# Pooling mixer under the feed-forward: half the pooled work placed behind the gate's last product, last norm one phase later, 20 early chunks of 22

## What was changed

Places in the chain move, no arithmetic does. EARLY goes from 17 to 20. Pieces of the pooled work on DVE and POOL go from places 20.8 to 21.95 to places 22.05 and later. The eight linear maps go from places 22.3, 22.8, ... to 22.85, 23.15, 23.65, ..., the third norm from 26.3 to 26.8, the sums of the last norm from 27.9 to 28.9 to 29.1 to 29.6, its root from 28.95 to 30.87, and its eight products h2 from one block at 28.95 to one every half phase from 31.3.

```diff
@@ -156,7 +156,7 @@
 WMAX = 696
 HW = S + 16
 ACTW = 688
-EARLY = 17
+EARLY = 20
 
 def halves(n):
     a = (n // 2) & ~1
@@ -183,10 +183,10 @@
 
 
 PY_ORDER = (6, 7, 0, 1, 2, 3, 4, 5)
-PY_T = (22.3, 22.8, 23.3, 23.8, 24.3, 24.8, 25.3, 25.8)
-
-SQ4_T = (26.9, 27.4, 27.4, 27.4, 27.9, 27.9, 28.4, 28.4)
-S4_T = (27.9, 27.9, 27.9, 27.9, 28.4, 28.4, 28.9, 28.9)
+PY_T = (22.85, 23.15, 23.65, 24.15, 24.65, 25.15, 25.65, 26.15)
+
+SQ4_T = (27.4, 27.9, 27.9, 27.9, 28.4, 28.4, 28.9, 28.9)
+S4_T = (29.1, 29.1, 29.1, 29.1, 29.6, 29.6, 29.6, 29.6)
 
 def fill_items(li):
     out = [("z", 0, 0), ("q", 1, 0), ("z", 0, 1), ("q", 1, 1), ("z", 0, 2), ("q", 1, 2), ("z", 0, 3), ("q", 1, 3)]
@@ -1297,7 +1297,7 @@
                 act.wait_ge(self.pool_done, ("act",) + q + (NFC - 2,))
             ins = act.act(self.ev2[i][:, 0:n], src, AF.Copy, scale=self.pgt[:, d:d + 1])
             ins.then_inc(self.act_done.h, self.act_done.mark(("ev2", li, r, i), *self.freed(key)))
-        yield from self.side.until(base + 26.3)
+        yield from self.side.until(base + 26.8)
         act.wait_ge(self.mm_done, ("s3", li, r, 7))
         self.act_root(self.span([6, 7], n), self.span([6, 7], n), (("r3", li, r), []), 1.0 / D)
         for i, d in enumerate(PY_ORDER):
@@ -1305,7 +1305,7 @@
             act.wait_ge(self.x2_by(i), ("x2", li, r, i))
             ins = act.act(self.h(d, a, b), self.x(d, a, b), AF.Square)
             ins.then_inc(self.act_done.h, self.act_done.mark(("sq4", li, r, d)))
-        yield from self.side.until(base + 28.95)
+        yield from self.side.until(base + 30.87)
         act.wait_ge(self.mm_done, ("s4", li, r, 7))
         self.act_root(self.span([6, 7], n), self.span([6, 7], n), (("r4", li, r), []), 1.0 / D)
 
@@ -1665,16 +1665,15 @@
         self.vec_sub(li, r, 0, self.ev[4])
         yield from self.side.until(base + 19.8)
         self.vec_pool_h(li, r, 4, self.hf[0], 16)
-        yield from self.side.until(base + 20.8)
+        yield from self.side.until(base + 22.05)
         self.vec_fin(li, r, 7, self.sbw, 16, self.hf[1], 16, self.pool_done, ("win", li, r, 7, 3))
         self.vec_sub(li, r, 1, self.ev[5])
-        yield from self.side.until(base + 21.8)
+        dve.wait_ge(self.vec_done, ("pooled", li, r, 7))
         self.vec_pool_h(li, r, 5, self.hf[1], 16)
-        yield from self.side.until(base + 21.95)
+        dve.wait_ge(self.vec_done, ("pooled", li, r, 0))
         self.vec_pool_h(li, r, 2, self.ev[4], 2)
-        yield from self.side.until(base + 22.05)
+        dve.wait_ge(self.vec_done, ("pooled", li, r, 1))
         self.vec_pool_h(li, r, 3, self.ev[5], 2)
-        self.vec_fin(li, r, 4, self.sa, 16, self.hf[0], 16, self.pool_done, ("win", li, r, 4, 2))
 
         q = (li - 1, r + 1) if r < 2 else (li, 0)
         dve.wait_ge(self.vec_done, ("act",) + q + (NFC - 1,))
@@ -1683,8 +1682,9 @@
         self.vec_four(li, r, 3, self.ev[5])
         self.vec_fin(li, r, 3, self.tmp[1], 0, self.ev[5], 2, self.vec_done, ("four", li, r, 3))
         yield from self.side.until(base + 22.85)
+        self.vec_fin(li, r, 4, self.sa, 16, self.hf[0], 16, self.pool_done, ("win", li, r, 4, 2))
         self.vec_fin(li, r, 5, self.sbw, 16, self.hf[1], 16, self.pool_done, ("win", li, r, 5, 2))
-        yield from self.side.until(base + 26.35)
+        yield from self.side.until(base + 26.85)
         a, b = POOLED[r], POOLED[r + 1]
         n = b - a
         for i, d in enumerate(PY_ORDER):
@@ -1696,8 +1696,8 @@
             if i > 1 and i % 2 == 0:
                 self.vec_x2(li, r, i - 1, a, b)
         self.vec_x2(li, r, 7, a, b)
-        yield from self.side.until(base + 28.95)
         for c in range(NCH):
+            yield from self.side.until(base + 31.3 + 0.5 * c)
             dve.wait_ge(self.act_done, ("r4", li, r))
             more = self.freed(("S4", li, r)) if c == 7 else []
             self.vdid(dve.stt(self.h(c, a, b), self.x(c, a, b), self.col(f"g{li}_2", c), self.span([6, 7], n),
@@ -2126,8 +2126,8 @@
             pool.wait_ge(self.x_by(li - 1, r, d), ("x", li - 1, r, d))
         pool.dma(self.wp[:, :], self.dram["w_pool"][li // 2]).then_inc(
             self.wp_landed.h, self.wp_landed.mark(("wp", li, r), by=16))
-        for c, places in ((6, (14.3, 14.8, 15.8, 16.3)), (7, (17.3, 18.3, 18.8, 19.8)), (4, (20.3, 21.3, 21.8)),
-                          (5, (21.95, 22.1, 22.2))):
+        for c, places in ((6, (14.3, 14.8, 15.8, 16.3)), (7, (17.3, 18.3, 18.8, 19.8)), (4, (20.3, 22.1, 22.15)),
+                          (5, (22.2, 22.25, 22.3))):
             hb = self.hf[c % 2]
             bufs = (self.sa, self.sbw) if c != 5 else (self.sbw, self.sa)
             n = POOLED[r + 1] - POOLED[r]
@@ -2163,7 +2163,7 @@
                 cur = out
         a, b = POOLED[r], POOLED[r + 1]
         for i, d in enumerate(PY_ORDER):
-            yield from self.side.until(base + 26.4 + 0.15 * i)
+            yield from self.side.until(base + 26.9 + 0.15 * i)
             if self.x2_by(i) is self.vec_done:
                 continue
             pool.wait_ge(self.vec_done, ("xm2", li, r, i))
```

## What the kernel has to compute

```python
def pool_mixer(h, pool_w, pool_scale):          # windows 2, 4, 8, 16 over four groups of 256 channels
    for gi, w in enumerate(POOL_WINDOWS):
        ...
        mean = (cs[:, hi] - cs[:, lo]) / cnt    # centred mean over w positions
        pooled = (mean - xf).astype(h.dtype)
        outs.append(jnp.einsum('bsc,cd->bsd', pooled, pool_w[gi]))
    return jnp.concatenate(outs, axis=-1) * pool_scale

def conv_ffn(h, w_up, conv_w, w_down):
    up = dwconv3(h @ w_up, conv_w)              # 2 x 2816 channels
    u, gt = jnp.split(up, 2, axis=-1)
    return (jax.nn.gelu(gt, approximate=True) * u) @ w_down

for i in range(DEPTH):
    ...                                         # mix of norm g[0]
    x = x + rmsnorm(mix, g[1])
    y = conv_ffn(rmsnorm(x, g[2]), ffn_w_up[i], ffn_conv_w[i], ffn_w_down[i])
    x = x + rmsnorm(y, g[3])
```

## The kernel as it stood

| what | before |
|---|---|
| time, median of 3 runs | 3046.13 us |
| time of the fastest run | 3044.85 us |
| span of the profiled execution, slowest core | 3040.1 us |
| PE busy | 2845.5 us (94%) |
| DVE busy | 1919.4 us (63%) |
| ACT busy | 1691.8 us (56%) |
| POOL busy | 1323.4 us (44%) |
| PE's share of the chain that ended last | 71% (DVE 17%, ACT 6%) |

### Its profile

How to read it: one execution, slowest core, us unless ns; L and a number is a source line. 1 busy time by engine, 2 the same in 40 slices (tenths; PEclk the granted TensorE clock), 3 DMA queues, 4 the chain that set the end, 5 groups by cost and what they waited for, 6 DMA issues and landing times.

```text
span 3040.1 us, 44041 instructions; the slowest of 8 cores (3030.3 to 3040.1 us)
## 1 busy us (share of the span) xinstructions
PE 2845.5 (94%) x18520; PEld 1606.6 (53%) x18520; DVE 1919.4 (63%) x2419; ACT 1691.8 (56%) x2207; POOL 1323.4 (44%) x1180
## 2 busy tenths in 40 slices
PE   4999988999999999999978999989999999999996
PEld 1333324666665665666632333256666666566664
DVE  4556665838577684837464576677484857767382
ACT  3677765536554555635446777834455555454342
POOL 4302365617455462525251125474372744545251
PEclk8999999999999999999989999999999999999998
DMA  6111323666556564666612022256674656657683
GB/s 166 42 18 32 63 41 57 113 106 115 97 99 110 87 116 77 111 111 104 113 34 49 15 49 49 42 84 117 105 120 83 112 96 98 109 107 137 112 143 87
DMA packets 73589, 268.11 MB, mean 88 GB/s; under 512 B 7856, under 2 KB 7984, under 8 KB 73392
## 3 DMA queue, kind: packets, MB, share of 16 engines
q0 software_dynamic: 61632, 241.20, 46.9%
q1 hardware_dynamic: 11760, 24.10, 2.5%
HBM read 498.05 MB, written 8.39 MB: 167 GB/s over the span
## 4 chain that ended last, share of the span: by engine, by line
PE 71%; DVE 17%; ACT 6%; DMA 2%; POOL 2%; issue 2%; SPq 0%; DVEq 0%; ACTq 0%; POOLq 0%
PE ps L250 71%; DVE tmp L264 8%; DVE hT L264 3%; ACT pt L256 1%; DVE at L264 1%; ACT tmp L255 1%; DMA xT<-xT 1%; ACT L256 1%; POOL at L260 1%; ACT ps L256 1%; POOL xT L260 1%; DVE ev L264 1%; ACT ps L255 1%; DVE hf L276 1%; DVE xT L264 0%
## 5 line engine op out<-in xcount | busy, mean ns | idle before, releaser
L250 PE MATMUL ps<-hT,w 128*128 128x344 bf16 (+3 forms) x9536 | 1535.3, 319 | 40.6 <-DMA w<-w_up 12.1
L250 PEld LDWEIGHTS ps<-hT,w 128*128 128x128 bf16 x9536 | 916.0, 98 | 627.1 <-issue 54.4
L264 DVE SCALAR_TENSOR_TENSOR tmp<-ps,prm,tmp 128x682 f32<-128x682 f32 (+4 forms) x1056 | 968.3, 927 | 371.5 <-ACT tmp L255 351.6
L255 ACT ACTIVATE tmp<-ps,prm 128x682 f32<-128x682 f32 (+4 forms) x528 | 436.3, 829 | 603.4 <-PE ps L250 601.6
L250 PE MATMUL ps<-act,w 128*128 128x342 bf16 (+5 forms) x4224 | 650.9, 310 | 19.4 <-DVE act L264 14.9
L256 ACT ACTIVATE pt<-ps,cst 128x1024 bf16<-128x1024 f32 x512 | 539.0, 1111 | 171.6 <-PE ps L250 171.5
L250 PEld LDWEIGHTS ps<-act,w 128*128 128x128 bf16 x4224 | 414.0, 98 | 230.3 <-DVE act L264 16.9
L260 POOL TENSOR_TENSOR act<-tmp,tmp 128x682 bf16<-128x682 f32 (+4 forms) x252 | 413.5, 1641 | 172.9 <-ACT tmp L255 171.4
L296 POOL DMA_DIRECT2D w<-w_up x264 | 152.5, 577 | 437.2 <-PE ps L250 395.6
L255 ACT ACTIVATE sqa<-ps 128x340 bf16<-128x340 f32 (+3 forms) x192 | 87.3, 455 | 391.7 <-PE ps L250 391.6
L255 ACT ACTIVATE tmp<-tmp 128x682 f32<-128x682 f32 (+4 forms) x264 | 201.8, 765 | 27.5 <-DVE tmp L264 27.3
(11 more groups left out here) (116 smaller groups left out, 2275.0 us busy)
## 6 DMA issues: line engine op xcount, KB each, us to landing
w<-w_up POOLq DMA_DIRECT2D x264, 512.0 KB, 5.6
w<-w_dn POOLq DMA_DIRECT2D x96, 704.0 KB, 7.3
w<-w_out POOLq DMA_DIRECT2D x32, 512.0 KB, 5.1
w<-w_in POOLq DMA_DIRECT2D x22, 512.0 KB, 5.8
xT<-xT SPq DMA_DIRECT2D x3, 2048.0 KB, 8.4
cos<-cosT SPq DMA_DIRECT2D x13, 256.0 KB, 2.7
wp<-w_pool POOLq DMA_DIRECT2D x6, 512.0 KB, 5.9
yT<-xT SPq DMA_DIRECT2D x8, 343.5 KB, 2.8
```

Source lines behind the costliest of these rows:

```text
L250: return self.ride(self.e.matmul(out, lhsT, rhs, start=start, stop=stop), last)
L255: return self.ride(self.e.activation(out=out, in_=in_, func=func, scale=scale), last)
L264: return self.ride(self.e.scalar_tensor_tensor(out=out, in0=in0, scalar=scalar, in1=in1, op0=op0, op1=op1), last)
```

## Timing with the edit

Run time went up by 0.9%.

| what | before | after |
|---|---|---|
| time, median of 5 runs | 3046.37 us | 3076.27 us |
| fastest run | 3044.85 us | 3072.04 us |
| ratio after to before | | 1.009, 95% interval 1.007 to 1.011 |
| span of the profiled execution, slowest core | 3040.1 us | 3070.4 us |
| PE busy | 2845.5 us (94%) | 2831.9 us (92%) |

A forecast was written before the change was run, and what follows sets the result against it. TensorE was taken to bound the six stretches with a chain but for a few waits. With 57 us saved and 6 x 8.9 = 53 spent, a few us faster: 3041 us, range 3016 to 3064.

The forecast's parts named there:

- The waits taken away: TensorE's waits for the gate's last product and last norm's squares go, with slow matmuls: about 9 us a chain, 54 over six.
- The maps in the middle of halves: In down-projections, seven linear maps each wait 0.75 us for ScalarE's eviction to free the banks: 5.3 us a chain lost.
- The h2 products in the up-projection: Two products in each of four up chunks overload VectorE: 5.6 us lost, banks hide about 2, so 3.6 us a chain.
- Less waiting late in the up-projection: TensorE waits less late in the up-projection: some 3 us more saved.
- The way to the other side that was named: Maps' short waits keep TensorE's clock low through part of each down-projection, 10 to 12 us a chain: 3110 us; chance 0.03.

## Review

### Why the prediction missed

The prediction said nearly no change, a few us faster; the kernel became 27 to 30 us slower. The main cause is the last norm's eight h2 products on VectorE, at the end of each pooling chain (the pooling mixer of one tile, run under the feed-forward of the next). The change moved them from the end of the down-projection, where VectorE was mostly idle, into the next up-projection, where VectorE has little time to give. The six up-projections behind a pooling chain grew from 643.2 to 681.9 us, and with seven of the eight products left out they took 640.8 us.

Point by point, over six chains:

- The waits taken away. The prediction said 54 us: TensorE's waits of 2.75 us for the gate's last product and 2.64 us for the last norm's squares, with smaller ones and the slow matmuls behind them. The mechanism was right. With the linear maps put back at the ends of halves the six down-projections took 374.3 us, against 427.8 before: 53.5 us on the slowest core. That the size fits so closely is in part luck. On the other cores of the kernel before they took 420.6 to 426.5 us, which makes it 46 to 52 us, and in two of the six chains the wait for the product was 1.70 us and not 2.75. Putting only the sums of the last norm earlier again brought a wait of 2.58 us back and cost 21.7 us. Going back from 20 to 17 early chunks brought no wait for the product back, so that wait went with the pooled work moved behind the product, not by the early chunks.
- The maps in the middle of halves. The prediction said 5.3 us a chain, from ScalarE's eviction that ends 2.4 us after a half while the next map comes after 1.65 us. The mechanism was right (seven waits of 0.46 to 0.78 us), the size too small: with the maps at the ends of halves the down-projections were 37.9 us shorter, 6.3 us a chain. The waits shown sum to only 4.7 us a chain; map to map one stretch has 5.05 us with a stop and 4.19 without, so a stop cost 0.86 us where 0.69 is shown.
- The h2 products in the up-projection: the step that failed. The prediction said 3.6 us a chain, from VectorE's sum of 6.1 us in each of four chunks against TensorE's 4.7, less 2 us that the PSUM banks hide. The chunk was read rightly (6.02 us), but the term ended with the fourth chunk. Measured were 6.45 us a chain, 38.7 us in all instead of 22. What was left out: with VectorE late, three of the next four products (the preceding tile's output times the root of its norm; counted in the chain read row by row) fell behind a product of GpSimd, and took 1.53 to 2.23 us instead of 0.86. With those four issued half a phase later the up-projections were 12.4 us shorter. So of 38.7 us about 12 went with these collisions. The other 26, 4.4 us a chain, go with the added work, and they are more than 3.6 too. TensorE's rows of the changed kernel give the same by an estimate: a first stop of 1.48 us, which cost 1.65, and two chunks of 6.03 and 6.02 us instead of 4.65 make it 4.4 us late when the last of these chunks starts. Four chunks of 6.02 would cost 5.5 us, so the banks hid about 1 us and not 2. No run isolates what they hide.
- Less waiting late in the up-projection. The prediction counted 3 us for it. Nothing came: the waits of 1.04, 0.46 and 0.32 us for VectorE before were 1.04, 0.45 and 0.35 us after. They stand ahead of the pooled pieces that were moved, so moving these could not shorten them.
- The way to the other side that was named, a lower clock through the many short stops of the maps, did not happen: the granted clock was 1.00 from 784 to 846 us, and 1.00 through the other five down-projections with a chain. The time went to that side all the same, by another way.

The predicted sum was 57 saved and 53 spent; by the stages' lengths it was 53.5 saved and 37.9 + 38.7 = 76.6 spent, a loss of 23 us instead of a gain of 4. Of these 27 us the mis-sized h2 term makes 17, the maps 6 and the late waits 3. That is for the core that ended last in each kernel. With the down-projections of the eight cores of the kernel before (420.6 to 427.8 us) the loss comes to 23 to 30 us, which reaches the measured 27 to 30; what lies outside these stages differs between cores.

On the collisions, the Trainium skill's page "SBUF — State Buffer" (section "Who interferes with whom") says that a VectorE instruction with two SBUF inputs contends with a GpSimd instruction that reads SBUF, not with one that only writes it. It calls the shared pair of ports an exclusive lock, and says that issue order decides who blocks. The trace agrees: the product of output and root reads two SBUF tensors, was issued 0.11 us behind GpSimd's product, took 2.23 us and was done 0.73 us after that one. An h2 product, which reads one of its inputs from PSUM, was issued at 867.55 us, 0.10 us behind a GpSimd product of 1.64 us, and kept its 0.92 us.

### What to carry to other kernels

Work moved away from a wait has to be priced at its new place by what the engine that takes it has left in each chunk: here VectorE needed 4.36 us of TensorE's 4.65 in an up chunk (the product of output and root starts at 866.35 and 870.71 us before), so that of 6.7 us of products put there 4.4 came out as TensorE's stops, and 2 more by collisions. Look also at what the shift does to the instructions behind it: an engine that falls late can meet another one at a shared resource, and the loss goes on after the added work has ended. And a side step that holds one pair of banks belongs where the eviction ahead of it has ended, which was at the end of a half here and not in its middle: the same change with the maps left at the ends of halves was 0.3% faster than the kernel before.

### What the hardware showed that was not expected

- One product on VectorE, 0.86 us alone, took 1.14 to 2.23 us when issued while GpSimd ran a product of 1.6 us; over the program this made 19.8 us of VectorE's time, in a kernel in which neither engine's work had changed. In seven such rows of three kernels it was done 0.73 to 0.74 us after GpSimd's product ended, wherever in that product it was issued.
- A stop of TensorE cost 0.17 us more than the idle time beside the matmul. One matmul of 340 columns lasts 0.305 us but is followed after 0.144 us, a difference of 0.16. The Trainium skill's page "TensorE: Matmul & The Clock Gate" (section "Single matmul latency") has (398 + N) / 2.4 ns for a single warm matmul, an estimate of 307 ns for 340 columns. The trace agrees with a mean of 307 or 308 ns in the up-projections looked at.
- Stops of 0.5 to 1.5 us every 5 to 6 us left the granted clock at 1.00, the higher of its two levels (2.4 GHz). Behind single stops of 2.75 and 3.60 us rows at the lower level (1.2 GHz) follow: 0.50 from 963 to 968 us in the kernel before, 0.71 on the mean of 10 us with h2 in one block. Behind the stop of 2.58 us with the sums earlier, the eight sums took 1.33 us at the higher level (granted 1.00). Behind the one of 2.64 or 2.65 us in the kernel before they took 2.39 us on one core and 1.33 to 2.43 us on the others, so the length of a stop alone did not settle it.
